# Four staging buffers and both head buffers loaded between the query projection and attention

## What was changed

There are four staging pairs instead of two, in a tensor of their own, so tile n waits for the stores of tile n-4. The v head buffers move to the place of the old staging tensor, the second q/k head buffer moves to where the v staging was, and the split probabilities are laid out anew. Behind the stores of tile 27 the queue loads q, k and v of both head 0 and head 1, which needs the stores of tiles 0 to 19 only. The barrier is gone: the first scores wait for the evictions of the tiles whose banks they overwrite. The last two chunks of w_o (one before) are loaded behind the stores of tile 31 and split during the output projection. ScalarE runs a one-element Exp behind its last staging copy, and TensorE runs 20 transposes with an unused result behind the first two blocks of scores.

```diff
+    STAGE0 = small_at[0]
     stage = small("stage", [P, 4, 512], F32R)
...
-                 for q, at_ in enumerate((RAW0 + 4 * CH * 4, R[1]))]
+                 for q, at_ in enumerate((RAW0 + 4 * CH * 4, R[0]))]
...
+    kq_stage = at("kq_stage", [P, 4, 2, 512], F32R, R[0] + 4 * 4096)
...
SyncE, 32 tiles in eight rounds c of four:
-                proj_load(sp, 7 + c)
+                if c < 7:
+                    proj_load(sp, 7 + c)
...
                 if c == 6:
-                    for q in range(2):
-                        sp.wait_ge(kq_out[q], 48 * 14)
+                    for q in range(4):
+                        sp.wait_ge(kq_out[q], 48 * 5)
+                        sp.wait_ge(v_out[q], 16 * T)
                     sp.wait_ge(f_out, 128)
                     sp.wait_ge(ones_out, 64)
                     sp.wait_ge(lo_done[PROJ[13][0]], PROJ[13][1] + 1)
-                    load_head(sp, 0, 0)
-                    for q in range(4):
-                        sp.wait_ge(v_out[q], 16 * T)
                     for q in range(2):
+                        load_head(sp, q, q)
                         load_values(sp, q, q)
-            proj_load(sp, 15)
-
-            for q in range(2):
-                sp.wait_ge(kq_out[q], 48 * 16)
-            sp.wait_ge(barrier, 4 * 1)
-            load_head(sp, 1, 1)
+            for i in range(14, 16):
+                proj_load(sp, i)
+
+            for q in range(4):
+                sp.wait_ge(kq_out[q], 48 * 8)
...
ScalarE (VectorE alike):
-            if n >= 2:
-                act.wait_ge(kq_out[n % 2], 48 * (n // 2))
+            if n >= 4:
+                act.wait_ge(kq_out[n % 4], 48 * (n // 4))
...
-            act.activation(stage[:, 2 * (n % 2), :], ps[:, n % 4, :], ACT.Copy, scale=scale).then_inc(kq_hi_done, 1)
-            if n % 4 == 3 and hi_next < 15:
+            act.activation(kq_stage[:, n % 4, 0, :], ps[:, n % 4, :], ACT.Copy, scale=scale).then_inc(kq_hi_done, 1)
+            if n % 4 == 3 and hi_next < 14:
...
-        meet(act, "act")
+        act.activation(row_sum[:, 1, 1, 0:1], halfneg[:, 0:1], ACT.Exp)
...
in pT_hi_ (high part of the turned probabilities):
+            if i == 4 and first:
+                for q in range(4):
+                    act.wait_ge(kq_out[q], 48 * 8)
...
output projection, ScalarE and VectorE:
-        hi(act, *PROJ[15])
+        for i in range(14, 16):
+            hi(act, *PROJ[i])
...
-                lo(dve, *PROJ[15])
+                for i in range(14, 16):
+                    lo(dve, *PROJ[i])
...
TensorE:
-        meet(pe, "pe")
...
+            if first:
+                pe.wait_ge(kq_lo_done, 30 + min(i, 2))
...
         for i in range(2):
             scores(0, 0, i, True)
+        for _ in range(20):
+            pe.transpose(ps[:, 5, 0:P], ident[:, :], ident[:, :])
         pair(0, True, False)
```

More of the change, by code:

```diff
@@ L176, in trunk @@
     heads_mem = [pack([(f"{n}_{q}", [P, S], F32R) for n in ("q1", "q2", "k1", "k2")], at_, at_ + 2 * CH * 4)
-                 for q, at_ in enumerate((RAW0 + 4 * CH * 4, R[1]))]
+                 for q, at_ in enumerate((RAW0 + 4 * CH * 4, R[0]))]
     v_stage = at("v_stage", [P, 4, 4, 2, HD], F32R, R[0])
-    v_head = [at(f"v_head{q}", [P, T, 2 * HD], F32R, R[0] + q * T * 2 * HD * 4) for q in range(2)]
+    kq_stage = at("kq_stage", [P, 4, 2, 512], F32R, R[0] + 4 * 4096)
+    v_head = [at(f"v_head{q}", [P, T, 2 * HD], F32R, STAGE0 + q * T * 2 * HD * 4) for q in range(2)]
     o_tok = at("o_tok", [P, T, D], F32, R[2])
     probs = at("probs", [P, 2, S], F32, RAW0 + 2 * CH * 4)
[L182 to L187, removed]
+    (hi3, lo3, hi1, lo1, *oT_raw) = pack(
+        [("group_hi3", [P, 8, 2 * P], F32R), ("group_lo3", [P, 8, 2 * P], F32R), ("group_hi1", [P, 4, 2 * P], F32R),
+         ("group_lo1", [P, 4, 2 * P], F32R), ("oT_raw0", [P, 4 * P], F32), ("oT_raw1", [P, 4 * P], F32)],
+        R[1], R[1] + 7 * 4096)
+    (hi2, lo2, hi0, lo0) = pack(
+        [("group_hi2", [P, 6, 2 * P], F32R), ("group_lo2", [P, 6, 2 * P], F32R), ("group_hi0", [P, 2, 2 * P], F32R),
+         ("group_lo0", [P, 2, 2 * P], F32R)], R[0] + 4 * 4096, R[0] + REG)
+    group_hi, group_lo = (hi0, hi1, hi2, hi3), (lo0, lo1, lo2, lo3)
     o_pair = pack([(f"o_pair{s}", [P, 4, 2 * HD], F32) for s in range(2)], R[1] + 7 * 4096, R[1] + REG)
@@ L218, in trunk @@
     consts = sem("consts")
-    x_in = [sem(f"x_in{t}") for t in range(T)]
     mix_in = sem("mix_in")
@@ L292, in trunk @@
     kq_lo_done = sem("kq_lo_done")
-    kq_out = [sem("kq_out0"), sem("kq_out1")]
+    kq_out = [sem(f"kq_out{q}") for q in range(4)]
     head_in = [sem("head_in0"), sem("head_in1")]
@@ L598, in _ @@
         for t in range(T):
-            sp.dma_start(h0[:, t, :], x[0, t * P:(t + 1) * P, :]).then_inc(x_in[t], 16)
+            sp.dma_start(h0[:, t, :], x[0, t * P:(t + 1) * P, :]).then_inc(h_moved[t], 16)
             if t == 0:
@@ L653, in _ @@
             for c in range(8):
-                proj_load(sp, 7 + c)
+                if c < 7:
+                    proj_load(sp, 7 + c)
                 for u in range(4):
                     n = 4 * c + u
-                    i, par = n // 2 % 8, n % 2
+                    i, q = n // 2 % 8, n % 4
                     half = n % 2
@@ L663, in _ @@
                     sp.dma_start(full[2 * i:2 * i + 2, :, cols].rearrange("h d n -> (h d) n"),
-                                 stage[:, 2 * par + jf, :].bitcast(F32)).then_inc(kq_out[par], 16)
+                                 kq_stage[:, q, jf, :].bitcast(F32)).then_inc(kq_out[q], 16)
                     for z in range(2):
                         sp.dma_start(aug[2 * i + z, 0:HD, cols],
-                                     stage[HD * z:HD * z + HD, 2 * par + ja, :].bitcast(F32)).then_inc(kq_out[par], 16)
+                                     kq_stage[HD * z:HD * z + HD, q, ja, :].bitcast(F32)).then_inc(kq_out[q], 16)
                 if c == 6:
-                    for q in range(2):
-                        sp.wait_ge(kq_out[q], 48 * 14)
+                    for q in range(4):
+                        sp.wait_ge(kq_out[q], 48 * 5)
+                        sp.wait_ge(v_out[q], 16 * T)
                     sp.wait_ge(f_out, 128)
@@ L826, in _ @@
                 .then_inc(v_out[n % 4], 16)
-        meet(pool, "pool")
         def add_halves(hd, s):
@@ L956, in _ @@
         for t in range(T):
-            act.wait_ge(x_in[t], 16)
+            act.wait_ge(h_moved[t], 16)
             act.activation(pool_x[:, t, :], h0[:, t, :], ACT.Square, accum_out=sumsq[:, t:t + 1]).then_inc(sq_done, 1)
@@ L1001, in v_copy @@
                 for i in range(2):
-                    act.wait_ge(h_moved[i], 16)
+                    act.wait_ge(h_moved[i], 32)
                 act.wait_ge(xhat_done, 2)
@@ L1041, in _ @@
             act.wait_ge(kq_ps, n + 1)
-            if n >= 2:
-                act.wait_ge(kq_out[n % 2], 48 * (n // 2))
+            if n >= 4:
+                act.wait_ge(kq_out[n % 4], 48 * (n // 4))
             elif n == 0:
-                act.wait_ge(f_out, 128)
+                for t in range(4, T):
+                    act.wait_ge(h_moved[t], 32)
+                act.wait_ge(xhat_done, T)
             scale = 1.0 if n < 16 else HD ** -0.5
-            act.activation(stage[:, 2 * (n % 2), :], ps[:, n % 4, :], ACT.Copy, scale=scale).then_inc(kq_hi_done, 1)
-            if n % 4 == 3 and hi_next < 15:
+            act.activation(kq_stage[:, n % 4, 0, :], ps[:, n % 4, :], ACT.Copy, scale=scale).then_inc(kq_hi_done, 1)
+            if n % 4 == 3 and hi_next < 14:
                 g = gain_kv if hi_next < 8 else gain_q if hi_next < 12 else None
@@ L1433, in _ @@
             scale = 1.0 if n < 16 else HD ** -0.5
-            dve.scalar_tensor_tensor(out=stage[:, 2 * (n % 2) + 1, :], in0=ps[:, n % 4, :], scalar=scale,
-                                     in1=stage[:, 2 * (n % 2), :].bitcast(F32), op0=ALU.mult, op1=ALU.subtract)\
+            dve.scalar_tensor_tensor(out=kq_stage[:, n % 4, 1, :], in0=ps[:, n % 4, :], scalar=scale,
+                                     in1=kq_stage[:, n % 4, 0, :].bitcast(F32), op0=ALU.mult, op1=ALU.subtract)\
                .then_inc(kq_lo_done, 1)
-            if n % 4 == 3 and lo_next < 15:
+            if n % 4 == 3 and lo_next < 14:
                 g = gain_kv if lo_next < 8 else gain_q if lo_next < 12 else None
@@ L1440, in _ @@
                 lo_next += 1
-        meet(dve, "dve")
         def max_(hd, i, first):
@@ L1512, in _ @@
                         oT_lo_(t + 2)
-                    dve.wait_ge(h_moved[t], 32)
+                    dve.wait_ge(h_moved[t], 48)
                 if c == 3 and t >= 1:
```

## What the kernel has to compute

```python
hn = rmsnorm(h, kv_norm)                      # before layer 1
k, v = heads(hn @ w_k), heads(hn @ w_v)
F = cumsum(log_sigmoid(hn @ w_f + b_f), axis=1)
...
q = heads(rmsnorm(h, mix_norm[1]) @ w_q)      # layer 1
s = q @ k.T * HEAD_DIM ** -0.5 + F[t] - F[s]
p = softmax(where(causal, s, -1e30))
h = h + (p @ v) @ w_o
h = h + hierarchical_moe(rmsnorm(h, ffn_norm[1]), ...)
```

## The kernel as it stood

| what | value |
|---|---|
| median of three runs | 1433.08 us (1430.7 to 1436.28) |
| the profiled execution's own time | 1430.86 us |
| its span in the trace | 1429.1 us |
| TensorE busy | 1214.2 us (85%) |
| mean granted clock of TensorE | 0.932 |
| TensorE share of the chain that ended last | 72% |
| last projection matmul starts | 710.24 us |
| first score matmul starts | 722.84 us |
| output projection starts (its first transposes) | 988.57 us |

### Profiler output for the unedited kernel

One profiled execution on the slowest core, in us unless ns is written; L12 is line 12 of the kernel. 1 busy time (PEld: TensorE's weight loads), 2 busy tenths in 40 slices (PEclk: granted clock), 3 DMA queues, 4 the chain that ended last, 5 costly groups with the idle time before them and its releaser, 6 DMA issues.

```text
span 1429.1 us, 24440 instructions
## 1 busy us (share of the span) xinstructions
PE 1214.2 (85%) x7414; PEld 1055.8 (74%) x7414; DVE 786.3 (55%) x1096; ACT 680.1 (48%) x1077; POOL 208.1 (15%) x362
## 2 busy tenths in 40 slices
PE   3894999999268999999869999998999599999930
PEld 3894787878266998787758888887999488787720
DVE  4456866765365322322158888886313756666827
ACT  3331865765265231212157777775103266666712
POOL 4001111111351220000001100110001111111026
PEclk8996999999769999999979999999999799999965
DMA  8812988985582354444655454441502199797837
GB/s 285 273 66 96 382 279 301 399 327 193 212 312 89 86 184 122 147 133 148 170 149 141 122 144 132 141 120 57 169 1 93 50 351 336 269 358 296 344 143 271
DMA packets 114952, 281.89 MB, mean 197 GB/s; under 512 B 15216, under 2 KB 48624, under 8 KB 114800
## 3 DMA queue, kind: packets, MB, share of 16 engines
q1 hardware_dynamic: 100576, 229.41, 47.4%
q0 software_dynamic: 14080, 50.34, 10.1%
q10 hardware_dynamic: 144, 0.52, 0.1%
HBM read 268.69 MB, written 74.45 MB: 240 GB/s over the span
## 4 chain that ended last, share of the span: by engine, by line
PE 72%; issue 7%; DVE 6%; DMA 5%; ACT 4%; POOL 3%; SPq 1%; ACTq 1%; POOLq 0%; DVEq 0%
PE ps L405 17%; PE ps L407 17%; PE ps L406 17%; PE ps L1538 5%; PE ps L1779 4%; PE ps L1766 3%; PE ps L1795 2%; PE ps L1767 2%; PE ps L1796 2%; DMA xn_d<-xn 2%; POOL yg L764 2%; PE ps L1554 1%; PE ps L1804 1%; DMA yg<-y_d,pos_i 1%; DVE w_lo L382 1%
## 5 line engine op out<-in xcount | busy, mean ns | idle before, releaser
L382 DVE TENSOR_TENSOR w_lo<-raw,w_hi 128x2048 fp32r<-128x2048 f32 x70 | 159.7, 2288 | 52.2 <-ACT w_hi L379 46.7
L405 PE MATMUL ps<-w_hi,xT_hi 128*128 128x512 f32 x368 | 151.8, 412 | 10.3 <-DVE w_lo L382 7.8
L407 PE MATMUL ps<-w_hi,xT_lo 128*128 128x512 f32 x368 | 145.3, 395 | 0.0
L406 PE MATMUL ps<-w_lo,xT_hi 128*128 128x512 f32 x368 | 143.9, 391 | 0.0
L379 ACT ACTIVATE w_hi<-raw 128x2048 fp32r<-128x2048 f32 x66 | 126.0, 1914 | 24.3 <-PE ps L407 24.0
L1448 DVE TENSOR_REDUCE neg_max<-ps 128x1 f32<-128x1024 f32 (+7 forms) x128 | 96.5, 755 | 39.7 <-PE ps L1768 27.2
L1072 ACT ACTIVATE group_hi<-ps 128x512 fp32r<-128x512 f32 (+2 forms) x192 | 87.7, 491 | 56.0 <-PE ps L1779 55.8
L1456 DVE TENSOR_TENSOR group_lo<-ps,group_hi 128x512 fp32r<-128x512 f32 (+2 forms) x192 | 100.3, 550 | 13.5 <-ACT group_hi L1072 12.0
L405 PE MATMUL ps<-hT_hi,w_hi 128*128 128x512 f32 x256 | 100.2, 391 | 2.1 <-issue 2.1
L406 PE MATMUL ps<-hT_lo,w_hi 128*128 128x512 f32 x256 | 99.7, 389 | 0.0
L407 PE MATMUL ps<-hT_hi,w_lo 128*128 128x512 f32 x256 | 99.7, 389 | 0.0
(11 more groups left out here) (237 smaller groups left out, 3183.3 us busy)
## 6 DMA issues: line engine op xcount, KB each, us to landing
raw<-in_w_gate SPq DMA_DIRECT2D x72, 512.0 KB
raw<-in_w_up SPq DMA_DIRECT2D x72, 512.0 KB
raw<-in_w_down SPq DMA_DIRECT2D x72, 512.0 KB
y_d<-y SPq DMA_DIRECT2D x46, 512.0 KB, 9.4
raw_third<-in_w_gate SPq DMA_DIRECT2D x32, 512.0 KB
raw_third<-in_w_up SPq DMA_DIRECT2D x32, 512.0 KB
raw_third<-in_w_down SPq DMA_DIRECT2D x32, 512.0 KB
xn_d<-xn SPq DMA_DIRECT2D x16, 512.0 KB, 2.6
```

The source lines that it names most:

```text
L382: dve.tensor_tensor(w_lo[:, s, :], src, w_hi[:, s, :].bitcast(F32), ALU.subtract).then_inc(lo_done[s], 1)
L405: pe.matmul(o, a_hi, b_hi, start=first, stop=False)
L406: pe.matmul(o, a_hi, b_lo, start=False, stop=False)
L407: return pe.matmul(o, a_lo, b_hi, start=False, stop=last)
```

## Measured

The kernel now needs 0.66% less time.

| | before | after |
|---|---|---|
| median of five runs | 1433.08 us (1430.70 to 1436.28) | 1422.42 us (1419.38 to 1427.00) |
| the profiled execution's own time | 1430.86 us | 1419.38 us |
| its span in the trace | 1429.1 us | 1417.5 us |
| mean granted clock of TensorE | 0.932 | 0.941 |

The ratio is 0.9934 with a 95% interval of 0.9913 to 0.9956. On 1433.08 us that is 1423.6 us (1420.6 to 1426.8): the change makes the kernel faster by 0.7%, 9.5 us (6.3 to 12.5).

What follows compares the result with a forecast made beforehand. The prediction took TensorE as the bound around the change, except in one 12.2 us gap before the scores. It summed 12.2 + 3.2 + 1 = 16.4 us off 1433.1, so 1416.7 us, range 1412 to 1423.

Steps and rivals of the forecast that it cites:

- Closing the gap: Between projection end and first scores: with four staging buffers evictions follow TensorE, so the whole 12.2 us without work go.
- From the first scores to the first turned probabilities: Start of head 0: 8.0 us become 4.8 with the table loaded earlier and the clock at 1.00, 3.2 us off.
- The rest of head 0 gives perhaps 1 us more: Head 0 after its first turned probabilities: previously begun at half clock, it gives perhaps 1 us more.
- last stores that land late and hold the fifth block of head 0: First head of attention: a smaller harm, called likelier than the half clock, leaving about 1423 us; no chance of its own.
- the burst grows from 3.6 to 4.1 MB: SyncE queue: 4.1 MB of head data instead of 3.6 with the chunk; head 0 comes first, with 17 us to land.
- the clock staying at half for three heads: Attention: first head's gaps keep TensorE at half clock, about 8 us more per head, near 1441 us; slower by over 0.5%: 0.02.

## Afterwards

### Why the prediction was right in direction and too large

**What made the kernel faster.** Before the change TensorE stood idle for 12.2 us between the projection and attention, because the last copies of query tiles out of PSUM waited (16.4 us the longest) for stores that stood in one queue behind a burst of head transfers and a chunk of w_o, and a barrier with that chunk's split followed. After the change the first scores start 0.65 us behind the last projection matmul. With four staging buffers in place but each tile waiting for the stores of two tiles back, all else as changed, TensorE waited 13.1 us for the second block of scores and the kernel took 1435.2 us, 1.0014 of the time before (0.9996 to 1.0032): the gain was gone. With the staging four deep but the barrier and the early load and split of a w_o chunk back, ScalarE waited 15.2 us for the chunk, and the kernel took 1441.3 us; the barrier and the early split were not put back one by one. So neither part does it alone. What counts is that nothing ahead of the scores waits for a transfer issued behind the burst.

**The burst is the cause of the length of the wait.** With the shallow staging but half the burst (head 1 loaded later) the copy waited 8.6 us instead of 23.5, ended that wait before the projection did, and the kernel took 1426.3 us, 0.9967 of the time before. The Trainium skill says in DMA: Bandwidth & Descriptors, section Queues, rings and completion order, that on each DMA engine descriptors are consumed in ring order; the traces agree, since a store issued by 711.73 us behind fourteen head transfers landed at 725.70, 14 us later, while the median landing over all k/q stores of that kernel is 2.3 us.

**Term by term.** The prediction took 16.4 us off, for 1416.7 us; the median is 1422.4 us, by the ratio 1423.6, so 10.7 or 9.5 us came off. The two profiled executions differ by 11.6 us, and the terms below account for the 4.8 us between 16.4 and that. The rest lies in the spread of whole executions: the profiled one of the changed kernel is the fastest of its five.

- Closing the gap, 12.2 us: from last projection matmul to first score matmul it went from 12.60 to 0.65 us, 11.95. Right.
- From the first scores to the first turned probabilities, 3.2 us by loading the exponential's table earlier and holding the clock: it went from 7.97 to 4.94 us, 3.03. Right; the clock was 1.00 where it had been 0.51. How the 3.03 us divide between the early table load and the clock is not shown, nor that the twenty transposes are what held the clock: no run leaves either out. The Trainium skill, ScalarE: Activation LUTs, section What ACT_TABLE_LOAD costs, gives 1283 ns for the load and a further 1380 ns of drain. The traces agree on the load, 1.28 us. They show no drain: before, the load began at 726.48 us and the exponential at 727.77; after, a copy ended at 710.79, the load ran from 710.80 for 1.28 us and the next instruction began at 712.10.
- "The rest of head 0 gives perhaps 1 us more": this is the step that failed. From the first turned probabilities to head 1's first scores it took 12.79 us instead of 11.43, so the rest of head 0 lost 1.4 us where 1 was to be gained, and by the end of attention a further 0.6 us had gone (0.4 of it a wait for head 2's load): 13.0 us were left of the 15.0 of the first two terms. The prediction had seen the cause, last stores that land late and hold the fifth block of head 0, but put it among the risks instead of into the sum. It had also noted that the burst grows from 3.6 to 4.1 MB and asked only whether head 0 would land in time, which it did; the stores issued behind the burst were the ones that came late, at 726.35 us, and ScalarE waited 3.9 us for them. With head 1's transfers issued four tiles earlier, the same bytes in two bursts, that wait was gone, the rest of head 0 took 10.26 us, 1.2 less than before the change, and head 1's first scores stood 16.2 us earlier against the projection than before: there the sum of 16.4 holds.
- The sum has no term for what comes behind attention: in the two profiled executions it gave back 1.8 us (13.0 and 0.4 ahead of it against 11.6 in the end). The output projection took 0.9 us more, with the clock at 0.51 from 976 to 983 us; with head 1's loads moved, earlier or later, the clock was 1.00 there in the profiled execution and the part took 113.5 us, so it varies by execution. The experts of layer 1 took 219.8 us against 217.8. They took 218.6 to 221.9 in the six other profiled kernels, so they were longer in all seven with the change's layout than in the one profile of before. Whether that is the change or chance is open: with one profile of before it can't be told.

**What was luck.** The prediction had priced the late stores at about 6 us, for 1423 us, and the result lies there. But the wait cost 2.5 us (by head 1's start with the burst split); the rest of the shortfall comes from behind attention and from the spread of executions, which the prediction did not name.

**The other side.** The forecast's way to a slower kernel, the clock staying at half for three heads, did not come; it was 1.00 from the first scores to the last head (0.99 over the stretch from 760 to 980 us). Its price of 8 us a head stood on no row.

### What to carry to other kernels

When one queue carries both small stores that a buffer waits for and a burst of loads, read where each store lands, not how deep the buffer is: split the burst, or issue the part whose data is ready earlier. Where two waits end close together, taking one away shows nothing until the other goes too, so look for every wait behind the same burst before pricing a change. And a wait that the change itself adds (here the fifth block on the last stores) belongs into the sum with the landing time that a longer burst gives it.

### What the runs showed of the hardware

- A store's landing time stretches with what was issued ahead of it: median 2.3 us over the k/q stores of the kernel after, at most 14.3 us behind the burst.
- The landing was longer than the bytes ahead of it, shared by all engines, explain. With the shallow staging, the stores of tile 28 landed at 725.70 us, while the sixteen DMA engines were busy for only a quarter of the last stretch before it. Its windows:

```profile
713.00:719.00 6.00, 0.94 (x5) 0.48 (x3) 0.00 (x0) 0.00 (x0) 0.00 (x0) 0.77 0.47 152
719.00:725.00 6.00, 0.00 (x0) 0.00 (x0) 0.00 (x0) 0.00 (x0) 0.00 (x0) 0.50 0.25 97
```

  It was a steady quarter, while nothing else ran:

```profile
716.00:720.00 4.00, 0.00 (x0) 0.00 (x0) 0.00 (x0) 0.00 (x0) 0.00 (x0) 0.53 0.25 87
720.00:724.00 4.00, 0.00 (x0) 0.00 (x0) 0.00 (x0) 0.00 (x0) 0.00 (x0) 0.50 0.26 100
```

  In the trace's packet records four packets are in flight at nearly every moment from 716 to 724 us, first of 4,096 bytes (the rows of the head loads), from about 722 us mostly of 2,048 (the rows of the stores). That is what four engines with loads left ahead of the stores, and twelve with none, would look like; the records do not name the engine. Two of each head's six q/k transfers have 68 rows, the other four 64, and 68 rows do not divide evenly among sixteen engines; whether these transfers are the ones that lie on few engines was not tested.
- The queue's own issue stretches too: a store issue that takes 0.34 us elsewhere took 8.65 us behind the burst before the change, and 6.65 us behind head 1's seven transfers and a chunk in the kernel with two bursts. From the timeline of that kernel:

```profile
672.61 6.65 SPq L667 DMA_DIRECT2D ql_d<-kq_stage  x1
...
710.34 0.34 SPq L667 DMA_DIRECT2D ql_d<-kq_stage  x1
```
